# Gathering the rows of an expert block with three bf16 products on a one-hot table in place of one float32 product

**Trace summary.** The page is one execution under the profiler, slowest core; times in us unless marked ns, Lnnn a source line. Parts: engine busy times, 40 slices in busy tenths (PEclk is TensorE's granted clock), DMA queues, the critical chain, the costliest instruction groups (busy, mean ns, idle before and its releaser), DMA issues.

```text
span 1323.0 us, 35242 instructions
## 1 busy us (share of the span) xinstructions
PE 1246.1 (94%) x15244; PEld 657.0 (50%) x15244; DVE 468.1 (35%) x1092; ACT 180.8 (14%) x466; POOL 72.5 (5%) x120
## 2 busy tenths in 40 slices
PE   4798899996999999999999999999999999999995
PEld 1696566684444444444444444444444444444442
DVE  0113355445333332333333233333233333323337
ACT  1123444403200000000000000000000000000003
POOL 2006112250000000000000000000000000000000
PEclk9899799997999999999999999999999999999998
DMA  9835197561899999999999999999999999999991
GB/s 324 321 128 189 52 307 247 172 238 48 321 405 422 422 421 360 382 421 422 422 422 419 346 421 422 421 423 420 397 379 421 422 423 422 419 355 421 422 421 78
DMA packets 77794, 459.66 MB, mean 347 GB/s; under 512 B 9124, under 2 KB 10804, under 8 KB 27712
## 3 DMA queue, kind: packets, MB, share of 16 engines
q1 hardware_dynamic: 69552, 437.98, 82.3%
q0 software_dynamic: 5072, 13.60, 3.2%
q10 hardware_dynamic: 3088, 6.84, 1.6%
HBM read 456.11 MB, written 3.19 MB: 347 GB/s over the span
## 4 chain that ended last, share of the span: by engine, by line
PE 82%; DVE 9%; issue 2%; ACT 2%; DMA 1%; DVEq 0%; ACTq 0%
PE ps L1787 37%; PE ps L1802 9%; PE ps L1828 8%; PE ps L1769 7%; PE ps L1502 5%; PE ps L1715 3%; PE ps L1464 3%; DVE gate_of L1316 2%; PE ps L1671 1%; PE ps L1447 1%; DVE sig L1332 1%; DVE lin L1335 1%; PE ps L1759 1%; ACT sig L884 1%; DVE glu L1329 1%
## 5 line engine op out<-in xcount | busy, mean ns | idle before, releaser
L1787 PE MATMUL ps<-ring,xT 128*32 128x256 f32 x6528 | 385.2, 381 | 0.8 <-DVE xT L1250 0.8
L1787 PEld LDWEIGHTS ps<-ring,xT 128*32 128x32 f32 x6528 | 198.2, 110 | 190.8 <-issue 77.4
L1802 PE MATMUL ps<-more_ring,aT 128*32 128x512 f32 x2048 | 232.7, 592 | 0.0
L1350 DVE TENSOR_TENSOR acc<-acc,ps 128x1024 f32<-128x1024 f32 x93 | 113.6, 1221 | 304.4 <-PE ps L1828 250.0
L1802 PEld LDWEIGHTS ps<-more_ring,aT 128*32 128x32 f32 x2048 | 66.8, 110 | 126.1 <-issue 115.0
L1787 PE MATMUL ps<-more_ring,xT 128*32 128x256 f32 x2176 | 124.3, 379 | 0.0
L1769 PE MATMUL ps<-hq,token_of 128*32 128x256 f32 x1632 | 96.5, 384 | 14.0 <-DVE gate_of L1316 13.9
L1828 PE MATMUL ps<-y_blk,gate_slots 64*128 64x512 f32 x384 | 108.1, 640 | 1.3 <-ACT y_blk L900 0.8
L884 ACT ACTIVATE sig<-glu 128x256 f32<-128x256 f32 x72 | 29.2, 405 | 539.0 <-DVE glu L1329 539.0
L1329 DVE TENSOR_SCALAR glu<-ps 128x256 f32<-128x256 f32 x72 | 29.2, 406 | 202.2 <-PE ps L1787 202.2
L1787 PEld LDWEIGHTS ps<-more_ring,xT 128*32 128x32 f32 x2176 | 70.1, 110 | 47.3 <-issue 1.6
(11 more groups left out here) (296 smaller groups left out, 875.0 us busy)
## 6 DMA issues: line engine op xcount, KB each, us to landing
ring<-in_moe_w SPq DMA_DIRECT2D x192, 1024.0 KB, 10.6
more_ring<-in_moe_w SPq DMA_DIRECT2D x192, 1024.0 KB, 12.1
ring<-in_ada_w SPq DMA_DIRECT2D x24, 1024.0 KB, 7.0
ring<-in_in_w SPq DMA_DIRECT2D x6, 960.0 KB, 13.6
latT<-in_cache_lat_t POOLq DMA_DIRECT2D x8, 512.0 KB, 3.9
lat<-in_cache_lat POOLq DMA_DIRECT2D x8, 512.0 KB, 4.4
ring<-in_out_w SPq DMA_DIRECT2D x4, 1024.0 KB, 6.5
x<-in_x_in ACTq DMA_DIRECT2D x3, 512.0 KB, 13.9
```

Source lines behind the costliest of these rows:

```text
L1350: nc.vector.tensor_tensor(acc[:, t, :], acc[:, t, :], z_pair(t), ALU.add).then_inc(S["z_added"], 1)
L1787: ins = nc.tensor.matmul(out.rearrange("p (a n) -> p a n", a=8), xT[:, g, 2 * j + k, :], w[:, k, :, q, :], start=False, stop=(j == 3 and k ...
L1802: ins = nc.tensor.matmul(out[q * SUB:(q + 1) * SUB, :], a_of(kt0 + k, g), w[:, k, c, :], start=(n == 8 and k == 0), stop=(n == 11 and k == 1))
```

**Starting point.**

| | before |
|---|---|
| time, median of 3 | 1324.83 us (1324.06 to 1324.83) |
| profiled execution, its own time | 1324.94 us |
| span of the profile | 1323.0 us |
| TensorE (PE) busy | 1246.1 us, 94% |
| VectorE (DVE) busy | 468.1 us, 35% |
| ScalarE (ACT) busy | 180.8 us, 14% |
| GpSimd (POOL) busy | 72.5 us, 5% |
| HBM read | 456.11 MB, 347 GB/s over the span |
| chain that ended last | PE 82%, DVE 9%, issue 2%, ACT 2%, DMA 1% |

**Reference program.**

```python
def moe_ffn(h, w_router, b_router, w_gate_up, b_gate_up, w_down, b_down):   # h: 384 x 1024
    logits = (h @ w_router + b_router).astype(jnp.float32)
    top_val, top_idx = lax.top_k(logits, TOP_K)          # 4 of 32 experts
    gate = jax.nn.softmax(top_val, axis=-1)
...
    def expert_block(args):
        tok, e = args
        gu = h[tok] @ w_gate_up[e] + b_gate_up[e]        # 1024 x 2048
        return clamped_swiglu(gu) @ w_down[e] + b_down[e]  # 1024 x 1024
...
    return jnp.zeros_like(h).at[slot_tok].add(y)
```

**Change tried.** Three bf16 parts of `h` (the rounded value, the rounded rest, and what is left) are computed once on POOL, a first copy after the products "gf", the rest after the first gather, which still reads the float32 rows through a float32 table `token_first`. All later gathers use `gather_split`: a bf16 table and three products for each tile, one per part, in the same PSUM accumulation. The buffers for the parts take the place of `mod_parts` and `gates`, which are dead by then, of rows of `h_kept`, and of unused room; `gfin` gets its own buffer, and the last squares are written to `acc`. TensorE waits for the three parts before the first split gather.

```diff
--- before.py
+++ after.py
@@ -189,8 +189,16 @@
 
     ring = sb("ring", [P, SLOTS, UNIT])
     x = sb("x", [P, NT, D])
-    mod_parts = sb("mod_parts", [P, MOD_GROUPS, 3, 512], BF16)
-    gates = sb("gates", [P, 2, D])
+    attn = ExitStack()
+    early_base = nc.sbuf_base
+    mod_parts = sb("mod_parts", [P, MOD_GROUPS, 3, 512], BF16, attn)
+    gates = sb("gates", [P, 2, D], F32, attn)
+    early_end = nc.sbuf_base
+    attn.close()
+    h_1 = sb("h_1", [P, NT, D], BF16)
+    h_2 = sb("h_2", [P, NP_T, D], BF16)
+    gfin = sb("gfin", [P, D])
+    assert early_base < nc.sbuf_base == early_end
     ident = sb("ident", [P, P])
     kind_sel = sb("kind_sel", [P, 2, P], BF16)
     before = sb("before", [P, 2, P], BF16)
@@ -204,7 +212,6 @@
     stat = sb("stat", [P, 68])
     cs = sb("cs", [P, KT, SUB])
 
-    gfin = gates[:, 0, :]
 
 
     pre = ExitStack()
@@ -237,14 +244,15 @@
     sinks = pb("sinks", [P, H + 1])
     sinks_s = pb("sinks_s", [P, H + 1])
     w_rt = pb("w_rt", [P, KT, NE])
-    b_rt = pb("b_rt", [P, NE])
-    fold = pb("fold", [P, NE])
     cT = pb("cT", [P, KT, 9])
     row_max = pb("row_max", [P, N_STAT])
     neg_max = pb("neg_max", [P, N_STAT])
     row_sum = pb("row_sum", [P, N_STAT])
     sink_e = pb("sink_e", [P, N_STAT])
     row_inv = pb("row_inv", [P, N_STAT])
+    kept_base = nc.sbuf_base
+    b_rt = pb("b_rt", [P, NE])
+    fold = pb("fold", [P, NE])
     rtr = pb("rtr", [P, 12, NE])
     mod_base = nc.sbuf_base
     mod_rows = pb("mod_rows", [P, 2, 512])
@@ -321,6 +329,8 @@
     gate_slots = sb("gate_slots", [P, NT * P], F32, moe)
     more_slots = sb("more_slots", [P, NT * P], F32, moe)
     assert nc.sbuf_base <= att_end, (nc.sbuf_base, att_end)
+    h_last = sb("h_last", [P, 2, D], BF16, moe)
+    assert nc.sbuf_base <= kept_base, (nc.sbuf_base, kept_base)
     sb("kept", [P, (work_base - nc.sbuf_base) // 4], F32, moe)
     assert nc.sbuf_base == work_base
     xT = sb("xT", [P, NSUB, KT, SUB], F32, moe)
@@ -330,12 +340,17 @@
     lin = sb("lin", [P, 2, NSUB, P], F32, moe)
     y_blk = sb("y_blk", [P, 512], F32, moe)
     y_more = sb("y_more", [P, 512], F32, moe)
-    token_of = sb("token_of", [P, NT, CAP], F32, moe)
+    token_of = sb("token_of", [P, NT, CAP], BF16, moe)
     gate_of = sb("gate_of", [P, NT, P], F32, moe)
     gate_more = sb("gate_more", [P, NT, P], F32, moe)
     sel_e = sb("sel_e", [96, SUB], BF16, moe)
     moe.close()
 
+    h_third = h_kept[:, 0:2, :].rearrange("p t d -> p (t d)").bitcast(BF16)
+    h_parts = ((h_1[:, 0, :], h_2[:, 0, :], h_last[:, 1, :]),
+               (h_1[:, 1, :], h_2[:, 1, :], h_third[:, 0:D]),
+               (h_1[:, 2, :], h_last[:, 0, :], h_third[:, 2 * D:3 * D]))
+    token_first = gate_more[:, :, 0:CAP]
 
     S = {}
     for name in (
@@ -350,7 +365,7 @@
             "block_ready gathered xT_ready head_done slots_turned glu_ready lin_ready gu_emptied sig_done gsg_ready act_ready actT_ready "
             "y_copied z_done z_added more_gathered more_xT_ready more_gates more_turned more_slots_ready "
             "more_glu_ready more_lin_ready more_gu_emptied more_sig_done more_gsg_ready more_act_ready more_actT_ready more_copied "
-            "fold_ready x_added fin_ss fin_root fin_ready fin_stored").split():
+            "part_step h_split fold_ready x_added fin_ss fin_root fin_ready fin_stored").split():
         S[name] = sem(name)
     slot_sem = [sem(f"slot_full{s}") for s in range(SLOTS)]
     more_sem = [sem(f"more_full{s}") for s in range(SLOTS)]
@@ -652,6 +667,23 @@
         step(nc.gpsimd.tensor_copy(bias_parts[NE:2 * NE, :], bias_p2[:, :]))
         nc.gpsimd.tensor_copy(bias_parts[2 * NE:3 * NE, :], bias_src).then_inc(S["bias_ready"], 1)
         pool.wait_ge(S["bias_ready"], 1)
+
+        splits = [0]
+
+        def part(ins):
+            splits[0] += 1
+            ins.then_inc(S["part_step"], 1)
+            pool.wait_ge(S["part_step"], splits[0])
+
+        filled(pool, "gf", 1, 1)
+        for t in range(NT):
+            part(nc.gpsimd.tensor_copy(h_parts[t][0], h[:, t, :]))
+        pool.wait_ge(S["gathered"], 1)
+        for t in range(NT):
+            part(nc.gpsimd.tensor_tensor(h[:, t, :], h[:, t, :], h_parts[t][0], ALU.subtract))
+            part(nc.gpsimd.tensor_copy(h_parts[t][1], h[:, t, :]))
+            nc.gpsimd.tensor_tensor(h_parts[t][2], h[:, t, :], h_parts[t][1], ALU.subtract).then_inc(S["h_split"], 1)
+            pool.wait_ge(S["h_split"], t + 1)
 
         pool.wait_ge(S["out_stored"], 16 * n_out)
 
@@ -872,7 +904,7 @@
         for t in range(NT):
             nc.scalar.activation(logit_exp[:, t, :], rtr[:, 4 + t, :], ACT.Exp, bias=stat[:, 50 + t:51 + t]).then_inc(
                 S["gates_exped"], 1)
-        nc.scalar.dma_start(gfin, g_final).then_inc(S["loaded_gfin"], 16)
+        nc.scalar.dma_start(gfin[:, :], g_final).then_inc(S["loaded_gfin"], 16)
         a.wait_ge(S["pos_turned"], 1)
         nc.scalar.copy(pos_T[:, :], ps[0:NE, Z[0][0], 0:NT * P]).then_inc(S["pos_T_ready"], 1)
         a.wait_ge(S["gate_turned"], 1)
@@ -944,7 +976,7 @@
 
         for t in range(NT):
             a.wait_ge(S["x_added"], n_ovf * NT + t + 1)
-            nc.scalar.activation(h_kept[:, t, :], x[:, t, :], ACT.Square, scale=float(D) ** -0.5,
+            nc.scalar.activation(acc[:, t, :], x[:, t, :], ACT.Square, scale=float(D) ** -0.5,
                                  accum_out=stat[:, 56 + t:57 + t]).then_inc(S["fin_ss"], 1)
             a.wait_ge(S["fin_ss"], t + 1)
             nc.scalar.activation(stat[:, 59 + t:60 + t], stat[:, 56 + t:57 + t], ACT.Sqrt, bias=stat[:, 65:66]).then_inc(S["fin_root"], 1)
@@ -1224,7 +1256,7 @@
         counted = bank("rank")[:, NT * NE:(NT + 1) * NE]
         step(nc.vector.scalar_tensor_tensor(picked[:, :, :], ranks, 1.0, chosen[:, :, :], ALU.add, ALU.mult))
         for t in range(NT):
-            last = nc.vector.tensor_scalar(token_of[:, t, :], slot_ids[:, 0, 0:CAP], picked[:, t, FIRST:FIRST + 1], None, ALU.is_equal)
+            last = nc.vector.tensor_scalar(token_first[:, t, :], slot_ids[:, 0, 0:CAP], picked[:, t, FIRST:FIRST + 1], None, ALU.is_equal)
         last.then_inc(S["first_ready"], 1)
 
         key, rank, col, big = tb[:, 0, :], tb[:, 1, :], tb[:, 2, :], tb[:, 3, :]
@@ -1421,7 +1453,7 @@
         for t in range(NT):
             v.wait_ge(S["fin_root"], t + 1)
             step(nc.vector.reciprocal(stat[:, 62 + t:63 + t], stat[:, 59 + t:60 + t]))
-            nc.vector.scalar_tensor_tensor(x[:, t, :], x[:, t, :], stat[:, 62 + t:63 + t], gfin, ALU.mult, ALU.mult).then_inc(
+            nc.vector.scalar_tensor_tensor(x[:, t, :], x[:, t, :], stat[:, 62 + t:63 + t], gfin[:, :], ALU.mult, ALU.mult).then_inc(
                 S["fin_ready"], 1)
 
 
@@ -1766,8 +1798,21 @@
                     cols = h[:, t, :].rearrange("n (k q c) -> n q k c", k=KT, q=4)
                     for q in range(4):
                         dst = out[q * SUB:(q + 1) * SUB, n * 256:(n + 1) * 256].rearrange("p (k c) -> p k c", k=KT)
-                        ins = nc.tensor.matmul(dst, token_of[:, t, g * SUB:(g + 1) * SUB], cols[:, q], start=(t == 0),
+                        ins = nc.tensor.matmul(dst, token_first[:, t, g * SUB:(g + 1) * SUB], cols[:, q], start=(t == 0),
                                                stop=(t == NT - 1))
+            return ins
+
+        def gather_split(groups, out):
+
+            for n, g in enumerate(groups):
+                for t in range(NT):
+                    rows = token_of[:, t, g * SUB:(g + 1) * SUB]
+                    for part in range(3):
+                        cols = h_parts[t][part].rearrange("n (k q c) -> n q k c", k=KT, q=4)
+                        for q in range(4):
+                            dst = out[q * SUB:(q + 1) * SUB, n * 256:(n + 1) * 256].rearrange("p (k c) -> p k c", k=KT)
+                            ins = nc.tensor.matmul(dst, rows, cols[:, q], start=(t == 0 and part == 0),
+                                                   stop=(t == NT - 1 and part == 2))
             return ins
 
         def turn_gates(src):
@@ -1838,7 +1883,7 @@
         def gather_next(i):
 
             pe.wait_ge(S["block_ready"], i + 2)
-            gather((0, 1), ps[:, XG, :]).then_inc(S["gathered"], 1)
+            gather_split((0, 1), ps[:, XG, :]).then_inc(S["gathered"], 1)
 
         def down_units(i, units, after=None):
 
@@ -1906,6 +1951,7 @@
             pe.wait_ge(S["v_emptied"], n_all["v"])
             down_units(i, (8, 9))
             pe.wait_ge(S["base_emptied"], NT)
+            pe.wait_ge(S["h_split"], NT)
             gather_next(i)
             down_units(i, (10, 11))
 
@@ -1913,7 +1959,7 @@
 
             pe.wait_ge(S["xT_ready"], i + 1)
             pe.wait_ge(S["block_ready"], i + 1)
-            gather((2,), ps[:, XG, :]).then_inc(S["more_gathered"], 1)
+            gather_split((2,), ps[:, XG, :]).then_inc(S["more_gathered"], 1)
             bias_products((0, 1))
             pe.wait_ge(S["y_copied"], i)
```

**After the run.** Run time stayed within half a per cent, down by 0.39%.

The changed kernel took 1318.99 us (median of 7 runs, 1317.14 to 1321.24) against 1324.39 us before (7 runs, 1323.95 to 1324.99): ratio 0.9961, 95% interval 0.9949 to 0.9973. That is 5.4 us less, where 22 us less were forecast, and outside the range.

What follows compares the result with a forecast made beforehand. TensorE was taken to bound the kernel in the expert-block stream. Savings of 20.8 us in 31 gathers and 1.3 us in four smaller ones made 22 us off 1324.8: 1303 us, range 1298 to 1312.

Steps and rivals of the forecast that it cites:

- off the path: After the first gather: POOL's split ends by 348 us, before the first new gather at about 357, so costs nothing.
- The estimate of POOL's own time: Split after the first gather: nine POOL operations at no more than 2.07 us each, 19 us, from 329 to 348.
- The gather's price: Gathers in the expert blocks: 72 bf16 products at 27 ns, 1.94 us instead of 2.61, so 0.67 us less each.
- the rival by which such a run would be issued at 40 ns a pair: New gathers: 72 load-product pairs issue slower than 16, gather 2.9 us, kernel about 1333 us; slower was given 0.05.
- The forecast of 22 us for all gathers: Expert-block stream: 20.8 us saved in 31 gathers on the path, 1.3 us more in four smaller gathers of big blocks.
- a deficit of 1.5 us in seven blocks: Weight stream: six faster blocks and a big one take 207 us against 209 us of transfers; 1 to 3 us of range.
- the 12 slots: Weight stream: the slots should absorb the transfer deficit, as the longest landing stays under the 26 us a reload can take.
- a longest landing of 22.7 us: Weight loads in the kernel before: longest landing, taken to be still under the 26 us or so a reload can take.

**Why the prediction was wrong.**

**The main cause.** The change saves 21.3 us in the stream of expert blocks and loses some 17 us ahead of it (17.2 in the profiles, from the router's logits to the first gather of bf16 parts). The split into three bf16 parts, nine POOL operations of 1.0 to 2.2 us right after the first gather, runs beside the routing chain of VectorE, the short operations on which the first block's second table product hangs. The result of that chain came 12.3 us late and TensorE stood still for 11.94 us. The float32 kernel with the split's twelve POOL operations added, their results unread, took 16.6 us more than without them; the changed kernel with the nine operations after the chain took 1304.88 us, 19.8 us less than the kernel before.

**The step that failed: the split was called off the path.** The prediction compared POOL's finishing time (at most 348 us) with the first gather that needs the parts (357 us). The estimate of POOL's own time was fair: the nine operations took 16.5 us and not 19, and ended at 345.4. What was missing is whom POOL holds up on the way. Several of VectorE's operations on 32 to 128 columns, 0.2 to 0.3 us by themselves, ended only with the POOL operation in progress: 2.04 us instead of 0.19 for one on 32 columns, 5.46 us instead of 0.86 for three on 128. When the POOL operations covered half the columns, that same operation took 1.08 us and the chain came 5.15 us late instead of 12.3. Not every operation was held: a reduction (0.25 us) and one with one operand in PSUM (0.19 us) ran beside a busy POOL at their usual speed.

The Trainium skill, "SBUF — State Buffer", section "Who interferes with whom", has this as a rule: VectorE and GpSimd share a pair of ports under an exclusive lock for the whole of an instruction, a VectorE operation contends when it is in a 2-port mode or has two SBUF inputs against a GpSimd operation that reads SBUF, and a reduction does not contend. The traces agree as far as they show it: every POOL operation of the split reads SBUF, a held operation with two inputs in SBUF ended 0.04 us behind POOL's (339.87 and 339.83 us), and the reduction and the operation with one input in PSUM were not held. Comparisons and products of one SBUF tensor with a scalar were held too (the three on 128 columns); the traces record no port mode, so they don't show whether these ran in a 2-port mode.

**A loss inside the loss: TensorE's clock.** Of the 17.2 us, 12.3 are the chain up to the table product and 3.2 the stretch behind the wait, where the granted clock was 0.50 (1.2 GHz) and 32 records took 3.64 us instead of 1.93. With TensorE multiplying the identity through the wait the clock stayed at 1.00 and the kernel was 3.3 us less above the kernel before (13.3 instead of 16.6 us). The Trainium skill, "TensorE: Matmul & The Clock Gate", section "What's actually happening", says that the gate is throttled by default and that activity releases it; the traces agree, 0.50 behind the idle wait and 1.00 behind the busy one.

**The first casts cost something too.** The last 1.7 us lie between the router's logits and the end of the first gather, where the prediction did not count the three first casts of POOL. They meet VectorE's work as well: an operation on 32 columns took 1.00 us beside a cast and 0.18 in the kernel before, and the first gather started 0.9 us later behind the logits. In the four other kernels with such casts it started 0.4 us (casts of half the columns) to 1.6 us later than in the kernel before. With the nine operations after the chain 1.8 us were still lost in this stretch. The other 0.8 us in the changed kernel are the gather itself, which took longer, at a granted clock of 0.61 instead of 0.69 (from 324 to 329 us). Whether the casts bring that about stays open, as no run left them out.

**The gather's price was right.** Forecast for a gather were 1.94 us for 72 bf16 products in place of 2.61 us for 24 float32 ones; it took 1.97 us in a plain block, 27 ns a product. The rate, read from a run of 16 products, held over a run of 72, so the rival by which such a run would be issued at 40 ns a pair did not come up. The forecast of 22 us for all gathers compares with 21.3 us from the first such gather to the end.

**The weight stream followed.** The prediction feared a deficit of 1.5 us in seven blocks and trusted the 12 slots to absorb it, with a longest landing of 22.7 us. That landing lies ahead of the stream, before 300 us; within the stream the longest was 19.2 us in the kernel before, 22.3 in the changed one and 22.8 with the nine operations after the chain. The median landing rose from 10.6 to 13.0 us in one half of the slots and from 12.1 to 14.3 us in the other. TensorE never waited for a transfer of expert weights, not even in the kernel of 1304.88 us.

**What to carry to other kernels.**

Before you call work on GpSimd free, look for VectorE operations on the critical path beside it, however short: one may be held until the end of GpSimd's instruction in progress. So look at what VectorE does in those microseconds, not only at when the result is needed. Here 16.5 us of GpSimd's work made a chain of short VectorE operations 12.3 us longer, and one wait that places the work after it was worth 14 us. And price a wait of TensorE with what follows it: 5 us of idle time already cost 3.3 us more at half the clock.

**What the runs showed of the hardware that was not expected.**

- A VectorE operation on 32 columns that reads two operands in SBUF took 2.04 us beside a POOL subtraction of 1024 columns, 1.08 us beside one of 512, and 0.19 us alone.
- The slow stretch of TensorE, at a granted clock of 0.50, cost 3.2 us after 11.9 us of idle time and 3.3 us after 5.3 us.
- POOL's time per operation fell less than by half with half the columns: 1.16 to 1.21 us instead of 2.12 to 2.17 for a subtraction, 0.61 instead of 1.04 for a cast of float32 to bf16.
